# Own-token products on four column quarters, joined local value products, woven turns of x2, other first loads and a shared last scaling in a hybrid encoder layer

### What is the reference?

```python
rms(x, g) = x * rsqrt(mean(x*x) + 1e-6) * g
head_rms(y) = y * rsqrt(mean(y*y, per head) + 1e-6)

h = rms(x, norm_mix_g)                            # x: 512 x 1024
rq, rk, rv, rg, sq, sk, sv, hq, hf, hi, ho, gates = split(h @ w_in)   # 1024 x 7424
y_a = head_rms(retention(rope(rq), rope(rk) / 8, rv)) * silu(rg)      # 4 heads, decay per head
y_b = softmax([rope(sq) @ rope(sk).T / 8 in chunk and chunk before, sinks])[..., :-1] @ sv
y_c = rms(hgrn2(silu(hq), hf, hi), hg_norm_g) * silu(ho)              # gated recurrence, 4 heads
x = x + sum_n(sigmoid(gates[n]) * (y[n] @ w_branch[n])) @ w_out
h = rms(x, norm_mem_g); m = rms(mem, mem_norm_g)                      # mem: 256 x 1024
x = x + softmax(h @ w_q @ (m @ w_k).T / sqrt(128)) @ (m @ w_v) @ w_o  # 4 heads of 128
h = rms(x, norm_ffn_g)
z = conv3_causal(h @ w_up, conv_w) + conv_b                           # 1024 x 5632
x = x + (silu(z[:, :2816]) * z[:, 2816:]) @ w_down                    # 2816 x 1024
return rms(x, final_norm_g)
```

### What was edited?

- Own products (`tiled`, the value products of both branches, `down`): each product of 64 tokens becomes two of 32 tokens, so that four lie on the four column quarters; each streams the same weight columns as before.
- Local value products (`so`): 16 products with 66 columns become 4 with 264, over all heads of one key-value group; the two groups lie on the two column halves.
- x2: its first half is turned between the own and the near products of `wm1`, its second half between the two slots' work of `u0`, whose own and near products go slot by slot; VectorE's work on the two halves goes half by half too.
- Start: the norm's gains come in one load with the first two tiles of the transposed input (`xg`), and all parameters (`par`) later on SyncE's queue; the first two weight slots and the input tiles lie in HBM in the order in which they are loaded; the first slot is split into high and low parts by quarters in place of halves.
- End: `x3 * gfin` is computed ahead of the norm's root; the last scaling is one half on VectorE and one on ScalarE.

```diff
-            for i in range(2):
-                half = slice(SLOT // 2 * i, SLOT // 2 * i + SLOT // 2)
-                sp.dma_start(raw[0][:, half], ws[0][:, half]).then_inc(raw_in[0] if i else EV["first_in"], 16)
-                for k in ((2,), (4, 6))[i]:
-                    load(xT[:, k:k + 2, :], xT_in[:, k:k + 2, :], f"x_in{k // 2}")
-            for i in range(2):
-                half = slice(SLOT // 2 * i, SLOT // 2 * i + SLOT // 2)
-                sp.dma_start(raw[1][:, half], ws[1][:, half]).then_inc(raw_in[1] if i else EV["second_in"], 16)
+            def half_slot(n, i, sem):
+                o = SLOT // 2 * i
+                sp.dma_start(raw[n][:, o:o + SLOT // 2],
+                             ws[n][P // 2 * i:P // 2 * i + P // 2, :].rearrange("p (b c) -> (p b) c", b=2)
+                             ).then_inc(sem, 16)
+
+            half_slot(0, 0, EV["first_in"])
+            load(xT[:, 2:4, :].rearrange("p k c -> p (k c)"), xT_in[1], "x_in1")
+            half_slot(0, 1, raw_in[0])
+            for i in (2, 3):
+                load(xT[:, 2 * i:2 * i + 2, :].rearrange("p k c -> p (k c)"), xT_in[i], f"x_in{i}")
+            half_slot(1, 0, EV["second_in"])
+            half_slot(1, 1, raw_in[1])
+            load(par[:, :], par_in, "par_in")
...
+            def own_of(slot, name, xo, i, n, halves_of=None):
+
+                pe.wait_ge(*landed(M_OF[slot]))
+                v = raw[RAW[M_OF[slot]][0]][:, :].rearrange("p (k c) -> p k c", c=512)
+                for k in range(4):
+                    kk = 4 * i + k
+                    if halves_of and kk % (n // 2) == 0:
+                        pe.wait_ge(*read(halves_of[kk // (n // 2)]))
+                    for s in range(2):
+                        for t in (0, QT):
+                            o = OWN * s + t
+                            pe.matmul(ps[o:o + QT, G[name].bank, 0:OB], xo[:, kk, t:t + QT],
+                                      v[:, k, OB * s:OB * s + OB], start=kk == 0, stop=kk == n - 1,
+                                      skip_group_check=True)
+
+            def near_of(slot, name, xn, i, n):
+
+                v = raw[RAW[M_OF[slot]][0]][:, :].rearrange("p (k c) -> p k c", c=512)
+                for k in range(4):
+                    kk = 4 * i + k
+                    for j in range(4):
+                        near = ps[QT * j:QT * j + HALO, G[name].bank, OB:BW]
+                        last = pe.matmul(near, xn[:, kk, :], v[:, k, QB * j:QB * j + QB], start=False,
+                                         stop=kk == n - 1, skip_group_check=True)
+                last.then_inc(split_used, 1)
+
             def tiled(slots, name, x, halves_of=None, between=None):
 
-                xo, xn = x
                 claim(name)
                 n = 4 * len(slots)
                 for i, slot in enumerate(slots):
-                    pe.wait_ge(*landed(M_OF[slot]))
-                    v = raw[RAW[M_OF[slot]][0]][:, :].rearrange("p (k c) -> p k c", c=512)
-                    for k in range(4):
-                        kk = 4 * i + k
-                        if halves_of and kk % (n // 2) == 0:
-                            pe.wait_ge(*read(halves_of[kk // (n // 2)]))
-                        for s in range(2):
-                            own = ps[OWN * s:OWN * s + OWN, G[name].bank, 0:OB]
-                            pe.matmul(own, xo[:, kk, :], v[:, k, OB * s:OB * s + OB], start=kk == 0,
-                                      stop=kk == n - 1, skip_group_check=True)
+                    own_of(slot, name, x[0], i, n, halves_of)
                 if between is not None:
                     between()
                 for i, slot in enumerate(slots):
-                    v = raw[RAW[M_OF[slot]][0]][:, :].rearrange("p (k c) -> p k c", c=512)
-                    for k in range(4):
-                        kk = 4 * i + k
-                        for j in range(4):
-                            near = ps[QT * j:QT * j + HALO, G[name].bank, OB:BW]
-                            last = pe.matmul(near, xn[:, kk, :], v[:, k, QB * j:QB * j + QB], start=False,
-                                             stop=kk == n - 1, skip_group_check=True)
-                    last.then_inc(split_used, 1)
+                    near_of(slot, name, x[1], i, n)
 
...
-                for j in range(4):
+                for i, (rows, probs) in enumerate(((P, sPA), (64, sPB))):
                     for v in range(2):
-                        o = ps[64 * v:64 * v + 64, G["so"].bank, T * j:T * j + T]
                         c = slice(64 * v, 64 * v + 64)
-                        pe.matmul(o, sv[:, 0, c], sPA[:, 2 * j + v, :], start=True, stop=False)
-                        last = pe.matmul(o, sv[0:64, 1, c], sPB[:, 2 * j + v, :], start=False, stop=True)
+                        o = ps[c, G["so"].bank, 0:HT].rearrange("p (a t) -> p a t", a=4)
+                        last = pe.matmul(o, sv[0:rows, i, c], probs[:, v:SW_H:2, :], start=i == 0, stop=i == 1,
+                                         skip_group_check=True)
                 end(last, "so")
...
                     for h in (0, 2, 1, 3):
                         o = T * (RET_ORDER.index(h) if kind == "r" else h)
-                        own = ps[OWN * (h // 2):OWN * (h // 2) + OWN, G[name].bank, P * (h % 2):P * (h % 2) + P]
-                        pe.matmul(own, src[:, k, o + HALO:o + T], value(kind, k, h), start=k == 0 and h % 2 == 0,
-                                  stop=k == KD - 1, skip_group_check=True)
+                        for t in (0, QT):
+                            row, first = OWN * (h // 2) + t, o + HALO + t
+                            pe.matmul(ps[row:row + QT, G[name].bank, P * (h % 2):P * (h % 2) + P],
+                                      src[:, k, first:first + QT], value(kind, k, h), start=k == 0 and h % 2 == 0,
+                                      stop=k == KD - 1, skip_group_check=True)
...
-            for e in range(2):
-                tiled([f"mo{e}"], f"wm{e}", parts(moT), ("moA", "moB") if e == 0 else None)
-            for e in range(2):
+            def x2_turned(e):
                 pe.wait_ge(*read(f"wm{e}"))
                 turned(f"x2T{e}", x2[:, e, :])
+
+            tiled(["mo0"], "wm0", parts(moT), ("moA", "moB"))
+            tiled(["mo1"], "wm1", parts(moT), None, lambda: x2_turned(0))
             def up_turned(i):
                 pe.wait_ge(*read(f"u{i}"))
                 turned(f"uT{i}", z[i % 2])
@@ -1017,15 +1035,25 @@
                     claim("dn")
                 for k in range(2):
                     for s in range(2):
-                        last = pe.matmul(ps[OWN * s:OWN * s + OWN, G["dn"].bank, :], act2[i % 3][:, k, :],
-                                         v[:, k, :, s, :], start=i == 0 and k == 0, stop=i == CH - 1 and k == 1,
-                                         skip_group_check=True)
+                        for t in (0, QT):
+                            o = OWN * s + t
+                            last = pe.matmul(ps[o:o + QT, G["dn"].bank, :], act2[i % 3][:, k, t:t + QT],
+                                             v[:, k, :, s, :], start=i == 0 and k == 0, stop=i == CH - 1 and k == 1,
+                                             skip_group_check=True)
                 last.then_inc(split_used, 1)
 
             for c in range(CH):
                 last_one = c == CH - 1
-                tiled([f"u{c}a", f"u{c}b"], f"u{c}", parts(x2T), ("x2T0", "x2T1") if c == 0 else None,
-                      (lambda: up_turned(CH - 2)) if last_one else None)
+                if c == 0:
+                    claim("u0")
+                    for i, slot in enumerate(("u0a", "u0b")):
+                        own_of(slot, "u0", parts(x2T)[0], i, KD, ("x2T0", "x2T1"))
+                        if i == 0:
+                            x2_turned(1)
+                        near_of(slot, "u0", parts(x2T)[1], i, KD)
+                else:
+                    tiled([f"u{c}a", f"u{c}b"], f"u{c}", parts(x2T), None,
+                          (lambda: up_turned(CH - 2)) if last_one else None)
...
-            act.dma_start(xT[:, 0:2, :], xT_in[:, 0:2, :]).then_inc(EV["x_in0"], 16)
+            act.dma_start(xg[:, 0:KD + 2 * W], xg_in).then_inc(EV["x_in0"], 16)
             act.wait_ge(EV["set_up"], 1)
             do(zero[:, 3:4], zero[:, 1:2], ACT.Copy)
+            act.wait_ge(EV["first_in"], 16)
+            for i in range(4):
+                part = slice(SLOT // 4 * i, SLOT // 4 * i + SLOT // 4)
+                if i == 2:
+                    act.wait_ge(*landed(0))
+                if i < 3:
+                    do(wH[0][:, part], raw[0][:, part], ACT.Copy, "first_hi")
+                else:
+                    q.sig(act.activation(wH[0][:, part], raw[0][:, part], ACT.Copy), hi_ready)
+                act.wait_ge(EV[f"x_in{i}"], 16)
+                for k in (2 * i, 2 * i + 1):
+                    if i:
```

(90 more changed lines are left out.)

### What did one profiled run look like?

One profiled execution on the slowest core, in us unless ns is written; L12 is line 12 of the kernel. 1 busy time (PEld: TensorE's weight loads), 2 busy tenths in 40 slices (PEclk: granted clock), 3 DMA queues, 4 the chain that ended last, 5 costly groups with the idle time before them and its releaser, 6 DMA issues.

```text
span 336.2 us, 8829 instructions; the slowest of 8 cores (333.1 to 336.3 us)
## 1 busy us (share of the span) xinstructions
PE 323.0 (96%) x3942; PEld 240.5 (72%) x3942; DVE 139.0 (41%) x372; ACT 116.7 (35%) x250; POOL 4.5 (1%) x12
## 2 busy tenths in 40 slices
PE   8499999999999999999999999999899999999993
PEld 3278889767777777999976787887677666666641
DVE  0483858849870711013119833306102233322242
ACT  1545829121207341320244133324124332222252
POOL 1020000000010000000000000000000000000000
PEclk9789999999999999999999999999999999999998
DMA  6999999469999886590289789999999999999901
GB/s 122 299 329 321 337 339 339 152 184 309 309 343 326 287 267 240 144 321 38 69 281 286 292 268 306 323 333 351 326 360 314 326 339 337 294 329 340 361 19 31
DMA packets 15954, 91.55 MB, mean 272 GB/s; under 512 B 1805, under 2 KB 4621, under 8 KB 5933
## 3 DMA queue, kind: packets, MB, share of 16 engines
q1 hardware_dynamic: 15565, 90.22, 82.1%
q10 hardware_dynamic: 304, 0.66, 0.9%
q0 software_dynamic: 48, 0.11, 0.1%
HBM read 90.72 MB, written 0.26 MB: 271 GB/s over the span
## 4 chain that ended last, share of the span: by engine, by line
PE 88%; DMA 6%; DVE 2%; ACT 2%; issue 1%; DVEq 0%; POOLq 0%
PE ps L703 29%; PE ps L713 15%; PE ps L630 9%; PE ps L632 8%; PE ps L631 8%; PE ps L1020 5%; DMA par<-par 3%; DMA raw<-ws 3%; PE ps L904 2%; PE ps L732 2%; PE ps L836 1%; PE ps L910 1%; PE ps L723 1%; PE ps L734 1%; PE ps L841 1%
## 5 line engine op out<-in xcount | busy, mean ns | idle before, releaser
L703 PE MATMUL ps<-raw,x2T 128*64 128x256 f32 x352 | 40.1, 380 | 0.0
L1287 DVE SCALAR_TENSOR_TENSOR cv<-ps,par,cv 128x64 f32<-128x64 f32 x88 | 18.9, 277 | 49.5 <-ACT cv L1052 49.1
L703 PE MATMUL ps<-raw,h_own 128*64 128x256 f32 x320 | 36.7, 382 | 0.0
L703 PEld LDWEIGHTS ps<-raw,x2T 128*64 128x64 f32 x352 | 24.9, 137 | 15.2 <-issue 4.0
L703 PEld LDWEIGHTS ps<-raw,h_own 128*64 128x64 f32 x320 | 22.1, 137 | 11.2 <-issue 0.7
L1052 ACT ACTIVATE cv<-ps,par 128x64 f32<-128x64 f32 x44 | 14.2, 402 | 37.0 <-PE ps L734 37.0
L630 PE MATMUL ps<-hH,wH 128*128 128x512 f32 x48 | 20.0, 417 | 4.5 <-DVE hL L1287 4.5
L1068 ACT ACTIVATE wH<-raw 128x2048 fp32r<-128x2048 f32 x7 | 13.4, 1908 | 29.7 <-DMA raw<-ws 17.5
L1052 ACT ACT_TABLE_LOAD x14 | 18.0, 1283 | 11.0 <-PE ps L713 9.6
L1020 PE MATMUL ps<-raw,act 128*64 128x512 f32 x88 | 21.1, 603 | 0.5 <-DVE act L1280 0.5
L713 PE MATMUL ps<-raw,x2T 128*2 128x128 f32 x704 | 21.2, 272 | 0.0
(11 more groups left out here) (304 smaller groups left out, 564.8 us busy)
## 6 DMA issues: line engine op xcount, KB each, us to landing
raw<-ws SPq DMA_DIRECT2D x76, 1024.0 KB, 13.2
raw<-ws SPq DMA_DIRECT2D x4, 512.0 KB, 13.1
xtok<-xw SPq DMA_DIRECT2D x1, 2048.0 KB, 21.4
vr<-ws SPq DMA_DIRECT2D x2, 1024.0 KB, 9.7
xT<-xT SPq DMA_DIRECT2D x3, 512.0 KB, 13.7
memT<-memT SPq DMA_DIRECT2D x1, 1024.0 KB, 6.2
decay<-decay SPq DMA_DIRECT2D x1, 528.0 KB, 11.9
xT<-xT ACTq DMA_DIRECT2D x1, 512.0 KB, 9.9
```

Of the source, the lines that this page charges most:

```text
L703: pe.matmul(own, xo[:, kk, :], v[:, k, OB * s:OB * s + OB], start=kk == 0, stop=kk == n - 1, skip_group_check=True)
L1287: emit(dve.scalar_tensor_tensor(o, a, s, b, op0, op1), to)
```

### How fast was the old version?

| | |
|---|---|
| median of 3 runs | 338.57 us (338.1 to 340.28) |
| profiled execution, its time | 338.1 us |
| its span, slowest core | 336.3 us |
| spans of the 8 cores | 333.1 to 336.3 us |
| granted clock of TensorE, mean of each core | 0.986 to 0.993 |
| PE busy | 323.0 us (96% of the span) |
| PEld (weight loads, beside PE) busy | 240.5 us (72%) |
| DVE, ACT busy | 139.0 us (41%), 116.7 us (35%) |
| DMA | 91.55 MB, mean 272 GB/s |
| weight loads of own products with x2T: L703 PEld x352 | 24.9 us busy, 137 ns each |
| weight loads of near products with x2T: L713 PEld x704 | 17.4 us busy, 85 ns each |
| chain that ended last | PE 88%, DMA 6%, DVE 2%, ACT 2%, issue 1% |
| TensorE's waits, the longest | 4.0 us (first product of `rk`, on DVE), 1.1, 1.0, 0.8 us |
| steps of the first group's products in the chain | 0.43 us each until 20.5 us, 0.24 us behind it |

### Faster or slower?

Run time went up by 1.6%.

The changed kernel takes 344.31 us (343.36 to 345.33, 4 runs) against 338.74 us for the kernel before (338.1 to 340.28, 4 runs): a ratio of 1.0158 with a 95% interval of 1.0112 to 1.0204. It is slower by 1.6%, where 329.0 us was forecast. In some executions the cores of one die run at a lower granted clock and take longer; the ratios leave these out, and those of the experiments are to the kernel before as timed again beside them (median 339.71 us). The spans of its cores lie further apart than before: 332.3 to 341.5 us.

A forecast was written before the change was run, and what follows sets the result against it. TensorE, busy for 96% of the span, was taken to set the time. Gains of 4 + 3 + 2.8 + 0.8 + 0.2 = 10.8 us, less 1 for new waits, gave 329.0 us, range 325.0 to 334.5.

The forecast's parts named there:

- Four products abreast: Own-product blocks on column quarters: twice the products, four abreast instead of two, so the arithmetic per block stays.
- The rival: Own-product blocks: 32-column weight loads take 71 ns, so 4.5 us a block, about 356 us; slower by over 1%: 0.06.
- A change of column form: Between own and near products: 0.15 us per change between halves and quarters; some 30 fall away, about 4 us.
- new waits on weights or VectorE: Whole kernel: 1 us taken off the summed gain, as VectorE's work does not get shorter.
- a step of 0.48 us: Turns of x2: one of two steps, 0.57 and 0.48 us, that weaving was to mostly hide.
- The start: Gains arrive with first inputs, first half slot split finer: 2.2 us at least, up to 2 more from clock; counted 3.
- The local value products: 16 products of 0.26 us in a row become four long ones, two abreast, about 1.2 us: 2.8 us less.
- Weaving the turns of x2: Turns of x2: weaving hides most of 0.57 and 0.48 us, counted as 0.8 us.
- The end: End of the kernel: gives 0.2 us.

### Why was the prediction wrong?

The main cause: TensorE ran out of instructions. Own tokens on four column quarters need twice as many own products, 5030 records in the kernel instead of 3942, and TensorE's instructions come in packets of 16 KB, 39 instead of 31, through the same 16 DMA engines as the weights. On the slowest core TensorE stood still 13 times for 12.7 us in all, mostly in the middle of a block, each time until 1.2 to 1.6 us after the next packet had landed. With only the own products back on the halves the kernel took 328.94 us (ratio to the kernel before 0.9687), so within this change the quarters cost 15.4 us. With as many products on halves, each over half the columns, it took 347.75 us with such gaps again (10.2 us): it is the number of products. With half of the weight bytes of the feed-forward left out of the changed kernel, the gaps of that stage went, and the time fell to 338.63 us: it is also what else the DMA engines carry.

The Trainium skill's page "Runtime: NRT & Kernel Launch", in "Instruction fetch mechanics", says that a sequencer fetches its instructions by DMA in blocks of 16 KiB while it runs the block before, and that a block boundary is mostly hidden. The packets of 16 KB agree; the hiding does not hold here, where the waits reached 3.0 us, and the measurement decides.

The prediction gave a slower kernel 0.06, and only by way of the weight loads; the kernel came out slower by another way.

Point by point:

- Four products abreast were to take the time of two. Right. A block of own products took 3.59 us on quarters and 3.60 on halves. The rival, that weight loads of 32 columns would hold their path for 71 ns each like those of 64 and so hold the block up (4.5 us a block), did not come: 704 of them took 23.3 us, 33 ns each by the same count.
- A change of column form was to cost 0.15 us, and some 30 were to fall away, 4 us. Right for one change: own products behind near ones fell from 3.60 to 3.45 us, near ones behind own ones from 1.86 to 1.75. A chunk of the feed-forward without a gap took 7.55 us (280.45 to 288.00 us) against 7.68 before. The sum over the kernel is not shown, as it could not be read apart from the gaps; the kernel with as many products on halves was 3.4 us slower than the change (347.75 against 344.31 us), with waits of 10.2 us in place of 12.7. The Trainium skill's page "TensorEngine Tiling (Array Packing)", under "Key Properties", says that changing the tiling mode drains TensorE; the 0.11 to 0.15 us agree.
- 1 us was taken off for new waits on weights or VectorE. This is the step that failed. The new waits were 12.7 us on the slowest core, and on neither: they were on instructions, which the profile does not name as a releaser. The prediction counted the columns that stream past and the weight loads, but took the supply of instructions as free. The rate shows what it asked for: a chunk of the feed-forward with its turn and its down product takes about 7.5 us and had 108 product records before (32 own, 64 near, 4 of the turn, 8 down), and 148 with the quarters. A sign stood among the rows that the prediction used. In the kernel before, between `wm1` and `u0`, the second turn of x2 starts at 243.51 us behind a step of 0.48 us that the chain calls issue; a 16 KB packet of the same queue came in the window 240.7 to 242.4 us, and none from there to the turn. The prediction took the step for a wait that weaving hides. By its times it is a gap of the same kind, which no run tested.
- Lost clock. Behind the gap of 2.97 us the granted clock was 0.50 from 167.6 to 170.4 us, the lower of TensorE's two levels (1.2 and 2.4 GHz), and 29 records of own products took 3.15 us where 32 take 1.86. A long gap is thus paid a second time. A short one also costs a little more than its length: the near products around the gap at 255.05 us took 1.30 and 0.82 us, 2.12 together, where a block of them without a gap takes 1.75. Which core has the longest gaps differs, and the slowest core gives the time: the spans went from 333.1 to 336.3 us before to 332.3 to 341.5 us.
- The start was to give 3 us. Right in kind, too small. ScalarE began at 8.11 us in place of 11.84, the first product ran at 10.49 in place of 15.04. TensorE did not idle ahead of it (4.0 us before) and kept its clock: the first steps took 0.24 us each at a granted clock of 1.00, not 0.43 at 0.51. The products behind the three key groups began at 44.64 us in place of 51.32: 6.7 us.
- The local value products were to take 2.8 us less. Right: 3.87 us in the kernel before, 1.19 in the changed one.
- Weaving the turns of x2 was to give 0.8 us. About half. With the own products on halves, the stretch from the value products of the cross-attention to the fold of x2 took 14.4 us against 14.8 before.
- The end was to give 0.2 us. Right: from the last down product to the end 8.1 us with the own products on halves, 8.3 before.

So the parts without the quarters gave 6.7 + 2.7 + 0.4 + 0.2 = 10.0 us; with the own products on halves the ratio of 0.9687 is 10.6 us of 338.74. That this kernel's 328.94 us meets the forecast of 329.0 is luck: the start gave 3.7 us more than was counted, which stands in for the 4 us of the quarters.

What stays open: how the weight stream holds the instruction packets up inside the DMA engines, and why some packets come so late. The longest gap of the slowest core began at 163.37 us, after the DMA engines had been nearly idle (share 0.02 from 158 to 161.5 us) and then filled (0.92 from 161.5 to 163.4 us). Open too is why one core had gaps of up to 4.7 us when the quarters alone were put on the kernel before (359.76 us, one core at 359.0 and the others at 340.4 to 348.8).

### What carries over to other kernels?

Before you cut a product into more and smaller ones, count the instructions that TensorE needs per microsecond beside the bytes that the DMA engines carry then: the change kept a block of own products at 3.6 us and still lost 15 us against the same kernel with its own products on halves, because a chunk's 148 product records in place of 108 had to be fetched beside a weight stream that kept the DMA engines at 96%. Read "issue" waits in the middle of a block, where no semaphore is waited for, together with the packets of the instruction queue. A change of several parts is better timed part by part: here one part hid a gain of 3.1%.

### What did the runs show of the hardware that was not expected?

- TensorE's instructions come in packets of 16 KB on a queue of their own (q8: 31 packets for 3942 product records and as many weight loads, 39 for 5030), and all 13 gaps of the changed kernel's slowest core ended 1.2 to 1.6 us after such a packet had landed.
- In the feed-forward the supply failed only with both many products and many weight bytes: 824 records in 55 us of the feed-forward ran without a gap beside a DMA share of 1.01 (own products on halves), and 1136 records ran without one beside a share of 0.67 (half the weights); at a share of 0.96 the changed kernel got 1031 records through in 55 us, busy for 51.58. In the stages before it gaps came at mean shares of 0.79 (60 to 137 us) and 0.72 (153 to 212 us), but in the windows 72 to 78, 80 to 86, 180 to 186 and 196 to 202 us, each ahead of a gap, the share was 0.97 to 1.01.
